# Projection pieces of the next head pair only beside whole attention tiles, with half a unit carried into the next pair

## What was changed

`p2_full` counts the whole tiles ahead of a step of a span (all steps for sq = 0). Pieces are handed out over these counts instead of over all steps. In the span sq = 0 only pieces 0 to 39 of its unit are made (Q, the first two K tiles and one V tile); pieces 40 to 79 follow in the first 30 whole steps of the next pair's span sq = 3, ahead of that span's own unit. The first pair's span sq = 3 has no late half before it, and the last pair now carries one late half. The loads of hT move with this: the load for the unit of the next span sq = 3 is issued in that span and no longer in the span sq = 0 before.

```diff
+P2_LATE = 40
+def p2_full(sq, l):
+    n = P2_LEN[sq] // 2
+    return l if sq == 0 else sum(x % n >= 16 for x in range(l))
+
+def p2_share(lo, hi, n, sq, l, l0, l1):
+    a, b = (min(hi, lo + max(0, p2_full(sq, x) - l0) * (hi - lo) // (l1 - l0)) for x in (l, l + 1))
+    return range(a, b)
+
 def p2_fill(hp, i):
     sq = P2_TILES[i][0]
-    n, l = P2_LEN[sq], i - P2_FIRST[sq]
-    lo, hi = (min(P2_PIECES, max(0, x - 2) * P2_PIECES // (n - 6)) for x in (l, l + 1))
-    return p2_unit(hp + 1, sq), range(lo, hi) if hp < 3 else range(0)
+    l, n = i - P2_FIRST[sq], p2_full(sq, P2_LEN[sq])
+    due = []
+    if sq == NR - 1 and hp:
+        due.append((p2_unit(hp, 0), p2_share(P2_LATE, P2_PIECES, n, sq, l, 0, 30)))
+    if hp < 3:
+        if sq == NR - 1:
+            due.append((p2_unit(hp + 1, sq), p2_share(0, P2_PIECES, n, sq, l, 31 if hp else 2, n - 2)))
+        elif sq:
+            due.append((p2_unit(hp + 1, sq), p2_share(0, P2_PIECES, n, sq, l, 1, n - 1)))
+        else:
+            due.append((p2_unit(hp + 1, 0), p2_share(0, P2_LATE, n, sq, l, 1, n - 1)))
+    return due
...
-            if hp < 3:
+            if p == 0 and 0 < hp < 3:
+                p2_load_hT(K, B, u)
+            if hp < 3 and p < 3:
                 p2_load_hT(K, B, u + 1)
...
-            u, pieces = p2_fill(hp, i)
-            for n in pieces:
-                p2_piece(K, B, u, n)
+            for u, pieces in p2_fill(hp, i):
+                for n in pieces:
+                    p2_piece(K, B, u, n)
```

More of the change, by code:

```diff
@@ L1239, in p2_vector @@
                 p2_y_evict(K, B, due)
[L1240 to L1243, removed]
+            for u, pieces in p2_fill(hp, i):
+                for n in pieces:
+                    if n % 8 == 7:
+                        p2_evict(K, B, u, n // 8, True)
     p2_y_evict(K, B, (3, 0))
```

## The program it belongs to

```python
h = rmsnorm(x, g_norm[l]) * (1.0 + scale[:, None, :]) + shift[:, None, :]
proj = h @ w_in[l]
q, k, v, f_logit, z_a, u, z_b, g_a, g_b = jnp.split(proj, offsets, axis=-1)
...
# forgetting_attention, 8 heads of 64, per block of 128 queries:
s = jnp.einsum('bqhd,bkhd->bhqk', qb, kb).astype(jnp.float32) * scale
s = s + F[:, :, q0:kend, None] - F[:, :, None, :kend]
s = jnp.where(s_idx[None, :] <= t_idx[:, None], s, neg)
p = jax.nn.softmax(s, axis=-1).astype(v.dtype)
outs.append(jnp.einsum('bhqk,bkhd->bqhd', p, vb))
...
# then an S5 state-space branch, gates, output projection, final RMSNorm
```

## The kernel as it stood

| what | us |
|---|---|
| time, median of 3 runs | 2846.8 (2842.81 to 2847.04) |
| the profiled execution's own time | 2844.21 |
| its span on the slowest core (core 3) | 2842.3 |
| spans of all cores | 2817.5 to 2842.3 |
| PE busy / ACT busy / DVE busy in the span | 2212.2 / 1696.9 / 989.1 |
| ACT exponentials (L1166), 1280 of them | 1136.2 |
| attention of the four head pairs | about 562 to 1818 |

### One profiled run, no edit

One profiled execution on the slowest core, in us unless ns is written; L12 is line 12 of the kernel. 1 busy time (PEld: TensorE's weight loads), 2 busy tenths in 40 slices (PEclk: granted clock), 3 DMA queues, 4 the chain that ended last, 5 costly groups with the idle time before them and its releaser, 6 DMA issues.

```text
span 2842.3 us, 54112 instructions; the slowest of 8 cores (2817.5 to 2842.3 us)
## 1 busy us (share of the span) xinstructions
PE 2212.2 (78%) x20114; PEld 1285.0 (45%) x20114; DVE 989.1 (35%) x1661; ACT 1696.9 (60%) x2198; POOL 564.3 (20%) x482
## 2 busy tenths in 40 slices
PE   5423344988998999989998888577774499999997
PEld 1123332545565555655565444344442144444443
DVE  5464665210122111211121000047666244444443
ACT  0365661388997999799997999524443133333332
POOL 4389863100000000000000000035553011111111
PEclk9655556999999999999999999888996799999999
DMA  6467744599124012311020000233332712222212
GB/s 190 137 178 168 200 126 127 203 92 142 49 76 131 31 46 76 119 36 65 32 93 9 1 5 5 97 107 109 115 106 70 239 49 81 81 88 90 90 60 89
DMA packets 156567, 270.67 MB, mean 95 GB/s; under 512 B 30690, under 2 KB 126754, under 8 KB 150298
## 3 DMA queue, kind: packets, MB, share of 16 engines
q1 hardware_dynamic: 121802, 232.05, 25.5%
q0 software_dynamic: 17872, 18.40, 5.4%
q10 hardware_dynamic: 16640, 16.78, 2.0%
HBM read 233.04 MB, written 60.39 MB: 103 GB/s over the span
## 4 chain that ended last, share of the span: by engine, by line
PE 55%; ACT 17%; DVE 9%; issue 7%; POOL 6%; DMA 3%; SPq 2%; ACTq 0%; DVEq 0%; POOLq 0%
ACT p_pT L1166 14%; PE p_s L1136 13%; PE g_pf L1838 11%; PE g_pf L1842 5%; PE p_o L1098 5%; PE p_b L1062 5%; PE v_pf L1424 4%; PE g_pf L1846 4%; PE p_b L1060 3%; ACT f_hT L517 1%; DMA p_hT<-hT_d 1%; DVE v_Xp L1610 1%; DVE f_hn L579 1%; PE p_s L1138 1%; DVE p_y L1236 1%
## 5 line engine op out<-in xcount | busy, mean ns | idle before, releaser
L1166 ACT ACTIVATE p_pT<-p_s,p_biasq 128x1024 bf16<-128x1024 f32 (+7 forms) x1280 | 1136.2, 984 | 119.0 <-PE p_s L1136 46.9
L1098 PEld LDWEIGHTS p_o<-V,p_pT 128*128 128x128 bf16 x8448 | 410.9, 98 | 235.5 <-issue 22.4
L1098 PE MATMUL p_o<-V,p_pT 128*128 128x65 bf16 x8448 | 467.1, 194 | 13.2 <-issue 12.8
L1136 PE MATMUL p_s<-QA,KA 128*128 128x512 bf16 (+3 forms) x1152 | 339.0, 361 | 53.6 <-ACT p_pT L1166 47.3
L1136 PE MATMUL p_s<-QB,KB 128*128 128x512 bf16 (+3 forms) x1152 | 340.4, 361 | 47.3 <-ACT p_pT L1166 41.2
L1652 POOL TENSOR_TENSOR v_SP<-v_t 128x512 bf16<-128x512 f32 x32 | 40.6, 1268 | 1300.1 <-DVE v_t L1539 1300.1
L380 PE MATMUL f_ptr<-id_b,f_hn 128*128 128x128 bf16 x512 | 62.2, 308 | 196.1 <-DVE f_hn L579 128.3
L1944 POOL TENSOR_TENSOR g_merged<-g_ma,g_mb 128x512 bf16<-128x512 f32 x64 | 81.2, 1268 | 549.2 <-DVE g_mb L1919 313.9
L1062 PE MATMUL p_b<-p_hT,p_wk 128*128 128x512 bf16 x512 | 164.3, 387 | 15.1 <-DVE QB L1190 15.0
L1060 PE MATMUL p_b<-p_wv,p_hT 128*128 128x128 bf16 x2048 | 164.7, 220 | 0.1
L1136 PEld LDWEIGHTS p_s<-QA,KA 128*128 128x128 bf16 x1152 | 88.6, 96 | 143.9 <-issue 121.9
(11 more groups left out here) (369 smaller groups left out, 3313.5 us busy)
## 6 DMA issues: line engine op xcount, KB each, us to landing
p_hT<-hT_d SPq DMA_DIRECT2D x32, 2048.0 KB, 8.6
f_x<-x SPq DMA_DIRECT2D x16, 2048.0 KB, 13.3
hT_d<-f_hT ACTq DMA_DIRECT2D x16, 1024.0 KB, 7.6
v_hT<-hT_d SPq DMA_DIRECT2D x8, 2048.0 KB, 9.2
g_x<-x SPq DMA_DIRECT2D x32, 512.0 KB, 6.0
out<-g_x SPq DMA_DIRECT2D x32, 512.0 KB, 2.9
f_early<-w_ada SPq DMA_DIRECT2D x12, 1024.0 KB, 7.6
v_tab<-tab_s SPq DMA_DIRECT2D x96, 128.0 KB, 3.2
```

The lines of the kernel that those rows point to most:

```text
L1098: ins = t.matmul(B.o[:, c0:c0 + 65], lhsT=p_t[:, qt * 128:(qt + 1) * 128], rhs=v_t[:, kt % 16, hl, :], start=False, stop=(last and qt % 4 ...
L1136: ins = t.matmul(s_t[:, c0:c1], lhsT=k_t[:, kt % 16 * 128:(kt % 16 + 1) * 128], rhs=q_t[:, c0:c1], start=True, stop=(not here))
L1166: act.done(a.activation(out=B.pT[g % 4][:, col:1024], in_=B.s[g % 2][:, col:1024], func=AF.Exp, bias=B.biasq[:, P2_BIAS[sq] + kt, h:h + 1] ...
```

## On the chip

The kernel now needs 0.58% less time.

The changed kernel took 2826.44 to 2829.09 us. The ratio of its time to that of the kernel before is 0.9942, with a 95% interval of 0.9924 to 0.996: a gain of about 16.5 us (11 to 22). All times and ratios here leave out, for every kernel, the executions in which the cores of a die showed a lower granted clock (2937.72 to 2956.9 us for the changed kernel, up to 3042.16 us for the kernel before). The profiled execution took 2829.09 us, and its slowest core (core 5) 2826.5 us; its cores lie between 2795.2 and 2826.5 us.

A forecast was written before the change was run, and what follows sets the result against it. ScalarE's exponentials were taken to bound the attention where pieces are few, TensorE where pieces are dense or tiles narrow. Three pairs at -8.0 us give -24, the last pair pays 0.5: 2846.8 - 23.5 = 2823 us, 80% range 2812 to 2837.

The forecast's parts named there:

- The 32-step span gains 11.8 us: 32-step span: pieces fall from 80 to 40, excess of 14.0 us shrinks to about 2, 37.6 to about 25.8 us.
- The 64-step span loses 4.5 us: 64-step span: 80 pieces share 30 whole steps, each 0.26 above 1.016 us, so 65.5 us against 61.0.
- a step with 2.67 pieces at 1.28 us: Whole steps of the 64-step span: TensorE binds, a piece costs about 0.2 us, a step takes about 1.28 us.
- a step with three pieces that was read as 1.37: Whole-width step before the change: 1.07 us of exp behind 0.30 us idle, 1.37 in all, TensorE-bound.
- The 128- and 96-step spans: minus 0.7 us together: 128- and 96-step spans: 1.25 to 1.33 pieces a whole step, below 1.38, about minus 0.7 us together.
- up to 1.38 pieces a whole step are nearly free: 64-step span before: at 1.38 pieces a step, 19 exps run back to back at 1.016 us, pieces nearly hidden.
- the forecast 0.5: Last pair's first span: pays 0.5 us for the late half it now carries.
- -8.0 us a pair: Attention spans of one pair together: -8.0 us, three pairs -24 us.
- The other side: Whole steps TensorE-bound at 1.10 us: 160 a pair lose 13 us against 8 gained, near 2863 us; slower given 0.05.

## Review

### Why the prediction was right

The main cause of the measured gain: the last span of each pair, 32 narrow steps, was bound by TensorE with 80 projection pieces in it, and now holds 40; it fell from about 37.7 to 27.8 us in each of three pairs (nearly 30 us in all). With this half unit carried over alone, at an even pace everywhere, the kernel became 24 us faster; the other part of the change alone, pieces only beside whole tiles, measured no difference (ratio 0.9997). Against this gain the change gives back 3.7 to 4.1 us in each 64-step span: with that one span at the even pace again, the kernel was 32 us faster than before where the change itself is 16.5 us faster.

Point by point:

- The forecast was 2823 us in a range of 2812 to 2837; 2826 to 2829 were measured. The gain was forecast at 23.5 us, from 2846.8, and measured at 16.5. The direction and the way it came were right: no work removed, a gain in the 32-step span and a loss in the 64-step span.
- "The 32-step span gains 11.8 us": it gained 9.9 us in the second pair. This term was mis-sized, and it is the largest part of the shortfall. The forecast let 40 pieces stick out by 2.2 us over a span without pieces (23.6), and 4.1 us were measured. One stop of 1.30 us of ScalarE is visible in it: TensorE waits 1.24 us for VectorE because the turn of the span before took one of the two banks in the middle of a tile. Banks were not in the sum; what makes up the rest was not taken apart.
- "The 64-step span loses 4.5 us": 3.7 to 4.1 us were measured, and putting its even pace back returned them (61.0 us). The forecast priced a step with 2.67 pieces at 1.28 us, from a step with three pieces that was read as 1.37; in the changed kernel a step with three pieces takes 1.33 us from one exponential to the next, one with two 1.11, and twelve in a row in the second pair took 15.21 us, 1.27 each. The price was right, and partly by luck. The row that it came from (0.30 us idle, then 2.14 us at 1191.53) holds two exponentials after one wait, (0.30 + 2.14) / 2 = 1.22 us each, and it stands on the diagonal, where TensorE had one product with V between scores and pieces, and not the eight of a whole tile. TensorE in the kernel before:

```profile
1191.27 0.19 PE L1098 MATMUL p_o<-V,p_pT 128*128 128x65 bf16 x1
1191.30 0.83 PE L1060 MATMUL p_b<-p_wv,p_hT 128*128 128x128 bf16 x12
```

- "The 128- and 96-step spans: minus 0.7 us together": in the second and third pair they came to plus 0.2 and plus 0.5 us. The step that failed is the reading that up to 1.38 pieces a whole step are nearly free. With 80 pieces beside its whole tiles the 128-step span takes 122.5 us, as long as with none; with 120 it takes 124.8, so 40 more cost 2.3 us there. The 40 pieces carried into the last pair cost 1.6 us for the forecast 0.5.
- Together: -8.0 us a pair was forecast, -6.0 and -5.6 were measured in the second and third.
- The first pair was taken to be like the others. It gained 10.9 us on the mean of the cores, of which 9.0 in its 128-step span, against 4.0 lost in the 96-step span. That is a part the forecast did not have, and it hid the shortfall of the other two. It goes with the pacing by whole tiles and not with the half carried over, as the last section shows, and a part of it may be that the profiled execution of the kernel before was a long one. Without these two spans the other fourteen add up to a gain of 15.9 us.
- The other side, whole steps at 1.3 pieces bound by TensorE at 1.10 us, did not come: a 128-step span with 96 whole steps, most of them at 1.3 pieces, took 124.8 us, 2.3 more than without pieces, and not the 8 that such steps would have added (96 x (1.10 - 1.016)).

In the profiled executions the mean of the cores gained 20 us (spans of 2829.3 and 2809.5 us) and the slowest core 16; against 15 later executions of the kernel before, with 2824.3 us on the mean of the cores, the three of the changed kernel (2810.4) gain 14. Within the attention the spread of the cores arises in the first pair, since from the second pair on they agree within 0.4 us a span.

What stays open: why the first pair's 128-step span gains about 6 us from the pacing where later ones gain 1.3. In each kernel it differs by 5 to 11 us between the cores (a standard deviation of 1.7 to 3.6 us).

### What to carry to other kernels

When filler work for one engine is hidden beside steps that another engine bounds, the room of a step is the difference of the two engines' times, and it must not be overdrawn anywhere: 1.38 pieces beside every step cost 3.4 us here in a span that takes 57.6 us without any, and 2.67 beside half of the steps and none beside the others cost 7.1, though the narrow steps were left free. Move filler out of the stretch where it is in excess (here 3.08 pieces beside narrow steps) into one with room, and leave an even pace alone where it already fits; and measure the parts of such a change apart, because one can eat a good third of what the other brings (11.7 of 29.8 us here).

### What the runs showed of the hardware that was not expected

The first pair's 128-step span runs while the DMA engines are over 90% busy, and there TensorE's granted clock was not full in most cores. The windows of the kernel before on core 3:

```profile
576.00:600.00 24.00, 22.29 (x250) 12.20 (x248) 3.98 (x5) 23.85 (x25) 0.00 (x0) 1.00 0.96 84
600.00:624.00 24.00, 17.70 (x193) 10.24 (x192) 1.38 (x2) 17.31 (x18) 0.00 (x0) 0.86 1.00 91
624.00:648.00 24.00, 17.11 (x213) 12.07 (x211) 2.29 (x4) 15.54 (x20) 0.00 (x0) 0.86 0.95 91
```

In the two windows at 0.86 TensorE was busy 17 of 24 us, and ScalarE as little. Over 556 to 690 us the clock, as the mean of the eight cores, was 0.949 before, 0.961 with only the half carried over (there this span's pace is that of before), and 0.979 after; the span took 141.0, 137.7 and 132.0 us. They go together, but no run here separates cause and effect.

What the runs do separate is the pacing. Nothing is carried into this span, so the kernels differ in it only by how its own 80 pieces are spread. In one profiled execution of each, the two kernels with the even pace took 139.3 us for it on the mean of their 16 cores (133.6 to 144.8); the four with pieces beside whole tiles only took 133.4 us on the mean of their 32 cores (127.0 to 139.9), at a clock of 0.96 to 0.98.

What was won there was partly given back at once: the 96-step span behind it took 91.3 us with the even pace and 93.1 with the other, on the same cores. In the changed kernel on core 5 VectorE waits for w_out, whose two loads in 550 to 760 us took 24.4 us (median) to land (the DMA engines were 98% busy from 556 to 690 us and 92% from 690 to 712), and the pieces stop with it. VectorE and ScalarE, a timeline each, and what TensorE waited for in 686 to 745 us (total, times, longest):

```profile
721.37 1.23 DVE L1255 TENSOR_TENSOR p_wo<-p_wo,gate_bc 128x1024 bf16<-128x1024 f32 x1 [29.34 <-DMA p_wo<-w_out]
```

```profile
726.02 1.11 ACT L1193 ACTIVATE p_pT<-p_s,p_biasq 128x1024 bf16<-128x1024 f32 x1 [12.40 <-PE p_s L1163]
```

```profile
PE p_b L1089 <- DVE QB L1217: 11.4, 1, 11.4
```

A wait of 29.34 us on VectorE, an engine that is busy 35% of the span, becomes 12.40 us of ScalarE standing, because the evictions stand behind it in VectorE's order: this core's first 96-step span took 105.0 us against 91.3 before.
